# The down projections of three feed-forward blocks computed as seven Strassen products in three segments

## The edit

Both factors of a down projection are cut into quadrants: the tokens into an early and a late half of 256, the output columns into two halves of 512, and the hidden width, segment by segment, into an upper and a lower half. The segments are 6, 8 and 8 blocks of 128 long, so that a half has m = 3, 4 and 4. In each segment the eight quadrant products are replaced by seven (the form with four sums of weights, T1 to T4, and four sums of tokens, S1 to S4). The weight side of each product is split in two parts, A and B, that pass through the four slots. VectorE makes the weight sums (`down_t`), the token sums (`down_sum`), the token rests (`token_lo`) and the weight rests of 3 of 14 parts (`part_lo`); GpSimd makes the other 11; ScalarE rounds all of them and copies PSUM banks twice a segment. After each segment VectorE adds the four quadrants of the result into SBUF (`add_out`). Quadrants of the early tokens are finished first in the last segment, and their norms follow while the late ones are computed. The same pattern replaces the down stage at the end of the kernel. Several semaphores are merged.

```diff
+SEGMENTS = ((0, 3), (6, 4), (14, 4))
+PARTS = 14
+(DP1A, DP1B, DP7A, DP6A, DP6B, DP7B, DP5A, DP5B, DP4A, DP4B, DP3A, DP3B, DP2A, DP2B) = range(1, PARTS + 1)
+PART_PRODUCT = ("P1", "P1", "P7", "P6", "P6", "P7", "P5", "P5", "P4", "P4", "P3", "P3", "P2", "P2")
+PART_HALF = (0, 1, 0, 0, 1, 1, 0, 1, 0, 1, 0, 1, 0, 1)
+DVE_PARTS = (DP5B, DP4B, DP3A)
+POOL_PARTS = tuple(p for p in range(1, PARTS + 1) if p not in DVE_PARTS)
+(DT3A, DT3B, DT2A, DT2B, DT1A, DT1B, DT4A, DT4B) = range(1, 9)
+(DS3, DS1, DS2, DS4) = range(1, 5)
...
-DOWN_SUBS = [2] * 7 + [1, 1] + [2] * 3
-assert sum(DOWN_SUBS) == KF
+assert sum(2 * _m for _k, _m in SEGMENTS) == KF
...
+        early, late = slice(0, HALF), slice(HALF, SEQ)
+        D11, D12, D21, D22 = at2(24576, 4, CW), at1(0, 4, CW), at1(4096, 4, CW), at2(26624, 4, CW)
+        d_t34, d_t2 = at2(11264, 4, CW), at2(22528, 4, CW)
+        PART_SOURCE = {"P1": D11, "P7": d_t34, "P6": d_t2, "P5": D12, "P4": d_t34, "P3": D22, "P2": D21}
...
+        def part_slot(s, part):
+
+            return (part + 1) % 4 if s % 2 == 0 else (part + 3) % 4
...
+        def down_banks(s):
+
+            return [(0, 2, 4)[(n + s) % 3] for n in range(3)]
...
-                    with pool.Fori(0, 2) as chunk:
-                        for lap3 in range(3):
-                            lo_lap(stage, LAP0[stage] + chunk * 3 + lap3, lap3)
+                    for s in range(SEGS):
+                        e = SEGS * int(stage[-1]) + s
+                        for part in POOL_PARTS:
+                            r, n = part_slot(s, part), len(part_ks(s, part))
+                            pool.wait_ge(dp_hi, PARTS * e + part)
+                            nc.gpsimd.tensor_tensor(w_lo[:, r, 0:n, :], part_source(s, part),
+                                                    w_hi[:, r, 0:n, :].bitcast(F32), ALU.subtract).then_inc(dp_lo_pool, 1)
...
+            def part_hi(d, s, part):
+
+                e, r, n = SEGS * d + s, part_slot(s, part), len(part_ks(s, part))
+                wait_source(act, e, PART_PRODUCT[part - 1], PART_HALF[part - 1])
+                if s == 0 and part <= 4:
+                    act.wait_ge(u_used, last_unit(d) + (P6_AT, P2_AT, P5_AT, P4_AT)[part - 1])
+                else:
+                    act.wait_ge(dp_used, PARTS * e + part - 4)
+                nc.scalar.activation(w_hi[:, r, 0:n, :], part_source(s, part), ACT.Copy).then_inc(dp_hi, 1)
+
...
+                for s in range(SEGS):
+                    part_hi(d, s, DP6A)
+                    token_hi(d, s, "P6")
+                    part_hi(d, s, DP6B)
+                    token_hi(d, s, "P5")
+                    bank_copy(d, s, 1)
+                    part_hi(d, s, DP7B)
+                    part_hi(d, s, DP5A)
+                    token_hi(d, s, "P4")
+                    token_hi(d, s, "P3")
+                    part_hi(d, s, DP5B)
+                    bank_copy(d, s, 2)
+                    part_hi(d, s, DP4A)
+                    part_hi(d, s, DP4B)
+                    part_hi(d, s, DP3A)
+                    token_hi(d, s, "P2")
+                    part_hi(d, s, DP3B)
+                    if s == SEGS - 1 and next_stage:
+                        upper_squares(0)
+                    part_hi(d, s, DP2A)
+                    if s < SEGS - 1:
+                        token_hi(d, s + 1, "P1")
+                    part_hi(d, s, DP2B)
+                    if s < SEGS - 1:
+                        part_hi(d, s + 1, DP1A)
+                        part_hi(d, s + 1, DP1B)
+                        token_hi(d, s + 1, "P7")
+                        part_hi(d, s + 1, DP7A)
...
-                def h_rest(k):
-                    dve.wait_ge(h_hi, KF * f + k + 1)
-                    V.tensor_tensor(ht_lo[:, k, :], H[:, k, :], ht_hi[:, k, :].bitcast(F32), ALU.subtract).then_inc(h_lo, 1)
...
+            def down_t(d, s, which):
...
+                    ins = V.tensor_tensor(d_t34[:, ks, :], D22[:, ks, :], D12[:, ks, :], ALU.subtract)
...
+                    ins = V.tensor_tensor(d_t2[:, ks, :], d_t34[:, ks, :], D11[:, ks, :], ALU.add)
...
+                    ins = V.tensor_tensor(D12[:, ks, :], D12[:, ks, :], D11[:, ks, :], ALU.subtract)
...
+                    ins = V.tensor_tensor(d_t34[:, ks, :], D21[:, ks, :], d_t2[:, ks, :], ALU.subtract)
...
+            def down_sum(d, s, name):
...
+                    ins = V.tensor_tensor(out_, hidden_part(s, "A11"), hidden_part(s, "A21"), ALU.subtract)
...
+                    ins = V.tensor_tensor(out_, hidden_part(s, "A21"), hidden_part(s, "A22"), ALU.add)
...
+                    ins = V.tensor_tensor(out_, d_s_f["S1"][:, 0:m, :], hidden_part(s, "A11"), ALU.subtract)
...
+                    ins = V.tensor_tensor(out_, hidden_part(s, "A12"), d_s_f["S2"][:, 0:m, :], ALU.subtract)
...
+            def token_lo(d, s, product):
...
+                dve.wait_ge(dk_hi, 7 * e + TOKENS_AT[product])
+                V.tensor_tensor(lo[:, 0:m, :], src, hi[:, 0:m, :].bitcast(F32), ALU.subtract).then_inc(dk_lo, 1)
+
+            def part_lo(d, s, part):
+
+                e, r, n = SEGS * d + s, part_slot(s, part), len(part_ks(s, part))
+                dve.wait_ge(dp_hi, PARTS * e + part)
+                V.tensor_tensor(w_lo[:, r, 0:n, :], part_source(s, part), w_hi[:, r, 0:n, :].bitcast(F32),
+                                ALU.subtract).then_inc(dp_lo_dve, 1)
+
+            def down(d, next_stage):
...
+                def quadrant(s, n):
+                    return PS[:, down_banks(s)[(2, 1, 2, 0)[n - 1]]:down_banks(s)[(2, 1, 2, 0)[n - 1]] + 2, :]
+
+                def add_out(s, n):
+                    e = SEGS * d + s
+                    dve.wait_ge(dp_used, PARTS * e + (DP5B, DP4B, DP3B, DP2B)[n - 1])
+                    if s == 0 and next_stage:
+
+                        dve.wait_ge(dk_lo, 7 * e + (1 if n == OUT22 else 7))
+                        V.tensor_copy(y[n - 1], quadrant(s, n)).then_inc(d_out, 1)
+                    else:
+                        if s:
+                            dve.wait_ge(d_out, out_at(d, s - 1, n))
+                        V.tensor_tensor(y[n - 1], quadrant(s, n), y[n - 1], ALU.add).then_inc(d_out, 1)
+
...
+                for s in range(SEGS):
+                    final = s == SEGS - 1
+                    down_t(d, s, DT1A)
+                    down_t(d, s, DT1B)
+                    if s:
+                        add_out(s - 1, OUT11)
+                    down_sum(d, s, "S4")
+                    token_lo(d, s, "P6")
+                    token_lo(d, s, "P5")
+                    down_t(d, s, DT4A)
+                    token_lo(d, s, "P4")
+                    token_lo(d, s, "P3")
+                    down_t(d, s, DT4B)
+                    part_lo(d, s, DP5B)
+                    if final:
+                        add_p7(OUT22)
+                        add_p7(OUT21)
+                    part_lo(d, s, DP4B)
+                    part_lo(d, s, DP3A)
+                    if final:
+                        last_pair(OUT22)
+                        if next_stage:
+                            gained(0)
+                    else:
+                        add_out(s, OUT22)
+                    token_lo(d, s, "P2")
+                    if final:
+                        break
+                    down_sum(d, s + 1, "S3")
+                    down_sum(d, s + 1, "S1")
+                    add_out(s, OUT21)
+                    down_sum(d, s + 1, "S2")
+                    token_lo(d, s + 1, "P1")
+                    add_out(s, OUT12)
+                    token_lo(d, s + 1, "P7")
+                    for which in (DT3A, DT3B, DT2A, DT2B):
+                        down_t(d, s + 1, which)
+                if next_stage is None:
+                    last_tile(0)
+                    last_tile(1)
+                    last_pair(OUT12)
+                    last_tile(2)
+                    last_tile(3)
+                    return
+                n = BY_HALF[next_stage]
+                base(0)
+                begin(0)
+                begin(1)
+                end(0)
+                end(1)
+                norm_tile(n, 0)
+                norm_tile(n, 1)
+                last_pair(OUT12)
+                gained(1)
+                half_lo(next_stage, 0, range(4))
+                base(1)
+                begin(2)
+                begin(3)
+                half_lo(next_stage, 0, range(4, KD))
+                end(2)
+                end(3)
+                norm_tile(n, 2)
+                norm_tile(n, 3)
+                half_lo(next_stage, 1, range(KD))
 
...
+                    else:
+                        down_t(f, 0, DT3A)
+                        down_t(f, 0, DT3B)
+                        token_lo(f, 0, "P1")
...
-                for k in range(10):
-                    h_rest(k)
+                down_sum(f, 0, "S3")
+                down_sum(f, 0, "S1")
                 unit_h(UNITS - 1)
-                for k in range(10, KF):
-                    h_rest(k)
```

(170 more changed lines are left out.)

455 lines of the change are left out of this document (353 added, 102 removed).

## The program it belongs to

```python
SEQ = 512; D_MODEL = 1024; DEPTH = 2
D_FF = ((8 * D_MODEL // 3 + 255) // 256) * 256
...
    for l in range(DEPTH):
        ...
        h = rms_norm(x, ffn_pre_g[l])
        y = (jax.nn.silu(h @ w_gate[l]) * (h @ w_up[l])) @ w_down[l]
        x = x + rms_norm(y, ffn_post_g[l])
...
    hn = rms_norm_2(h, norm2_g)
    ffn = (jax.nn.silu(hn @ w_gate) * (hn @ w_up)) @ w_down
    return h + ffn
```

## Where the time went without the edit

| | before |
|---|---|
| time, median of 3 runs | 2081.0 us |
| time of the profiled execution's span | 2078.5 us |
| TensorE matmul busy | 2042.8 us (98%) |
| TensorE weight load busy | 1782.4 us (86%) |
| VectorE busy | 1231.9 us (59%) |
| ScalarE busy | 942.5 us (45%) |
| GpSimd busy | 562.7 us (27%) |

### One profiled run, no edit

How to read it: one execution, slowest core, us unless ns; L and a number is a source line. 1 busy time by engine, 2 the same in 40 slices (tenths; PEclk the granted TensorE clock), 3 DMA queues, 4 the chain that set the end, 5 groups by cost and what they waited for, 6 DMA issues and landing times.

```text
span 2078.5 us, 31236 instructions
## 1 busy us (share of the span) xinstructions
PE 2042.8 (98%) x12414; PEld 1782.4 (86%) x12414; DVE 1231.9 (59%) x1825; ACT 942.5 (45%) x1579; POOL 562.7 (27%) x422
## 2 busy tenths in 40 slices
PE   7999999999999999999999999999999999999999
PEld 6876799999887886789999887888888889999987
DVE  6957458776305657458776305477566436777700
ACT  4347454445324237554455325455543524545511
POOL 3401220001544301230000643444565431000252
PEclk9999999999999999999999999999999999999999
DMA  5310023232333310033232322221211322333232
GB/s 196 122 51 20 23 92 122 89 116 92 112 92 101 122 41 12 32 92 113 91 122 89 115 91 60 83 59 54 63 56 56 112 81 82 105 99 122 76 117 71
DMA packets 129019, 178.85 MB, mean 86 GB/s; under 512 B 10035, under 2 KB 77934, under 8 KB 128878
## 3 DMA queue, kind: packets, MB, share of 16 engines
q1 hardware_dynamic: 128286, 175.24, 26.6%
q10 hardware_dynamic: 592, 1.64, 0.2%
HBM read 174.76 MB, written 2.10 MB: 85 GB/s over the span
## 4 chain that ended last, share of the span: by engine, by line
PE 43%; issue 42%; POOL 8%; DVE 5%; ACT 2%; DMA 0%; POOLq 0%; DVEq 0%; ACTq 0%
PE PS L1967 10%; PE PS L1969 10%; PE PS L1968 10%; POOL w_lo L701 7%; PE PS L2283 2%; PE PS L2320 2%; PE PS L2474 1%; PE PS L2259 1%; DVE nmax L1561 1%; PE PS L2436 1%; PE PS L2449 1%; PE PS L2021 1%; PE PS L2225 1%; PE PS L2290 0%; PE PS L1973 0%
## 5 line engine op out<-in xcount | busy, mean ns | idle before, releaser
L701 POOL TENSOR_TENSOR w_lo<-R,w_hi 128x1024 fp32r<-128x1024 f32 (+1 forms) x152 | 368.5, 2434 | 1103.8 <-ACT w_hi L796 1044.5
L1967 PE MATMUL PS<-xt_hi,w_hi 128*128 128x256 f32 (+1 forms) x1216 | 367.9, 303 | 0.0
L1969 PE MATMUL PS<-xt_hi,w_lo 128*128 128x256 f32 (+1 forms) x1216 | 361.3, 297 | 0.0
L1968 PE MATMUL PS<-xt_lo,w_hi 128*128 128x256 f32 (+1 forms) x1216 | 361.2, 297 | 0.0
L1967 PE MATMUL PS<-w_hi,xt_hi 128*128 128x512 f32 x848 | 343.6, 405 | 6.9 <-DVE xt_lo L1329 4.0
L1969 PE MATMUL PS<-w_hi,xt_lo 128*128 128x512 f32 x848 | 331.5, 391 | 0.0
L1968 PE MATMUL PS<-w_lo,xt_hi 128*128 128x512 f32 x848 | 331.1, 390 | 0.0
L796 ACT ACTIVATE w_hi<-R 128x1024 fp32r<-128x1024 f32 (+1 forms) x164 | 166.4, 1026 | 318.0 <-PE PS L1969 317.9
L1968 PEld LDWEIGHTS PS<-xt_lo,w_hi 128*128 128x128 f32 x1216 | 232.8, 191 | 6.9 <-issue 1.0
L1967 PEld LDWEIGHTS PS<-xt_hi,w_hi 128*128 128x128 f32 x1216 | 232.8, 191 | 6.8 <-issue 1.0
L1969 PEld LDWEIGHTS PS<-xt_hi,w_lo 128*128 128x128 f32 x1216 | 232.7, 191 | 6.6
(11 more groups left out here) (326 smaller groups left out, 3787.1 us busy)
## 6 DMA issues: line engine op xcount, KB each, us to landing
R<-in_w_in SPq DMA_DIRECT2D x40, 512.0 KB, 3.8
R<-in_w_down SPq DMA_DIRECT2D x40, 512.0 KB, 3.3
UW<-in_w_gate SPq DMA_DIRECT2D x36, 512.0 KB, 4.0
UW<-in_w_up SPq DMA_DIRECT2D x36, 512.0 KB, 5.0
raw<-in_w_in SPq DMA_DIRECT2D x36, 512.0 KB, 3.6
R<-in_w_out SPq DMA_DIRECT2D x24, 512.0 KB, 3.4
R<-in_w_ffn_down SPq DMA_DIRECT2D x20, 512.0 KB, 3.4
UW<-in_w_ffn_gate SPq DMA_DIRECT2D x18, 512.0 KB, 3.9
```

The lines of the kernel that those rows point to most:

```text
L701: nc.gpsimd.tensor_tensor(w_lo[:, r, 0:subs, :], raw_of(stage, lap)[:, r, 0:subs, :], w_hi[:, r, 0:subs, :].bitcast(F32), ALU.subtract).th ...
L1967: mm(out_, a_hi, b_hi, start=start, stop=False, **kw)
L1968: mm(out_, a_hi, b_lo, start=False, stop=False, **kw)
L1969: return mm(out_, a_lo, b_hi, start=False, stop=stop, **kw)
```

## On the chip

The edit cost 5.9% of the run time.

The kernel became slower: 2203.05 us (median of 4, 2202.54 to 2204.83) against 2080.78 us before, a ratio of 1.059 with a 95% interval of 1.0575 to 1.0605. That is 122 us. The forecast was 2122 us, with a range up to 2165 us.

The account below looks back on a forecast made before the run. TensorE was taken to bound the down stages; 15 us a stage saved, but GpSimd and VectorE taking turns (74 + 70 = 144 us) makes stages about 134 instead of 120 us, 42 us slower in all: 2122 us, range 2040 to 2165.

Parts of the forecast that it names:

- The gain: Down stages: 462 matmuls for each projection in place of 528; the 66 saved worth 15 us a stage, 45 us in all.
- the time a stage needs if the two take turns: Down stages: GpSimd and VectorE exclude each other, 144 us needed; a stage takes some 135 to 140 us instead of 120.
- 74 us of GpSimd: Down stages: GpSimd's 11 parts a segment, 28 operations at 2.4 us and 5 at 1.29 us, take 74 us a stage.
- 74 us of VectorE, entered as 70: Down stages: VectorE's sums, rests and three parts, about 61 operations of 1.22 us, 74 us; put into the sum as 70.
- 10 us made beforehand: Down stages: about 10 us of the 144 us is done before TensorE comes to it.
- 5 us of matmuls behind the last operation: Down stages: 5 us of matmuls follow the last GpSimd or VectorE operation, added to the stage.
- overlap: Down stages: ScalarE and PSUM work beside, exclusion perhaps not full; brings a stage to about 134 us, 42 us slower in all.
- The forecast's rival: Down stages: exclusion only partial, parts made ahead, TensorE keeps pace; 45 us less some 5 us of waits, 2041 us; faster 0.27.

## Looking back

### Why the direction was right and the size was not

**The main cause.** The kernel is 122 us slower because two-input operations of VectorE and the subtractions of GpSimd, both reading SBUF, exclude each other. The change put some 75 us of the one and 74 us of the other into each stretch of 105 us of matmuls. VectorE's 128x1024 operation takes 1.21 us with GpSimd idle and 2.2 to 3.4 us with it at work, GpSimd's 3.26 instead of 2.4. In the first down stage the 63 sums and rests of VectorE took 116.5 us where the shortest of the same shapes come to 75.1, and GpSimd's 32 subtractions 98.7 us in place of 71.6. VectorE's 15 adds and copies out of PSUM took 16.0 us, as long as their shortest. TensorE then waits 3.9 to 11.4 us in each segment for the token rest of one product, P6: what rounding leaves over of a sum of hidden activations. It stands late in VectorE's queue. With GpSimd's subtractions cut to an eighth of the columns the kernel took 2073.2 us, 130 us less. With GpSimd just as long at work but only writing (three fills a part, 83 us a stage) it took 2065.9 us. With all weight rests moved to VectorE it took 2134.6 us, 68 us less, though that engine then did more. With only that token rest placed earlier in VectorE's queue it took 2184.2 us, 19 us less, so the order is a small part. That the exclusion is the cause is shown.

The page "SBUF — State Buffer" of the Trainium skill, section "Who interferes with whom", states just this rule: a VectorE instruction with two SBUF inputs contends with a GpSimd instruction that reads SBUF, not with one that only writes it. The runs agree: 2.2 to 3.4 us against 1.22 us beside a fill. The copy out of PSUM, 1.21 us beside a working GpSimd, fits the same section, by which an instruction with at most one SBUF input outside the two-port modes is not held up.

**The gain was sized well.** The prediction valued the 66 matmuls that go in each stage at 15 us. With GpSimd only filling, the stages took 110.4, 110.3 and 108.9 us in place of 123.1, 123.2 and 120.6, some 12 to 13 us less, with about 3 us of waits for that token rest left in each. With GpSimd's subtractions cut short they took 110.5 to 113.5 us, some 10 us less.

**The step that failed: the time a stage needs if the two take turns.** That the two would take turns was right; what a stage then takes was sized too low. The prediction added 74 us of GpSimd and 74 us of VectorE, entered as 70, to 144 us. It took off 10 us made beforehand, added 5 us of matmuls behind the last operation, and took off a few us more for overlap, for which it gave no number, to arrive at 134 us in place of 120, a loss of 14 us a stage. The runs show losses of 37.0, 37.2 and 29.7 us, with stages of 160.1, 160.4 and 150.3 us. Four things were left out or sized wrong.

- The work made beforehand. VectorE had done 4 us of its sums and rests when the first down stage began, not 10.
- The rest of VectorE's queue. The 74 us are its operations with two inputs in SBUF alone. In the first two stages it also carries 16 us of adds and copies out of PSUM and some 16 us more, mostly for the norms of the next stage. GpSimd doesn't hold up those out of PSUM, but they stand before the sums and rests that TensorE waits for. The third stage has only 2 us of the latter, and its loss is 7 us smaller; that the one explains the other wasn't tried.
- The two engines don't stay busy in turns. A weight part has only four slots to go through. When TensorE waited for P6's token rest it freed no slot, ScalarE rounded no further part, and GpSimd then sat idle for 11.7 us of a 55 us segment. The 144 us, less what is made beforehand, were about the least that the two need (where they alternate, a pair of their operations took 3.3 to 3.4 us), and the prediction went below it.
- The clock. Each of the nine waits for P6's token rest, the longest 11.4 us, was followed by 6 to 13 matmuls at half speed (granted clock 0.50 around the one of 10.0 us). Together with those behind shorter waits they make 39 steps of 0.43 us in place of 0.227 in the first stage, about 8 us, and 8 to 10 us in each of the two others. The mean clock of the run fell from 1.000 to 0.969. The prediction had no term for it.

How the surplus splits between these four was not measured, but for the clock.

**A term that was missing: the hand-over to the next stage.** Behind the first and second down projection another 9.9 and 9.8 us are lost. This is not the contention: with GpSimd's subtractions cut short it stayed, at 11.3 and 11.7 us. TensorE's transposes of the early tokens, and its wait for the fourth of the next stage's weight slots, in the kernel after:

```profile
673.70 1.97 PE L2498 MATMUL PS<-ident,R 128*128 128x128 f32 x8 [5.12 <-DVE R L1539]
...
695.17 0.80 PE L2444 MATMUL PS<-w_hi,xt_hi 128*128 128x512 f32 x1 [6.17 <-POOL w_lo L832]
```

GpSimd may begin that slot's subtraction only when all four token tiles are updated. Before, it began 10.0 us after the first transposes (646.31 against 636.35 us). After the change it began 18.9 us after them (692.57 against 673.70), and as much with short subtractions. It stood behind the two-step norms of the late tokens and ScalarE's rounding of the slot, which was placed behind these norms. That this order is the cause is read from the trace and wasn't tried. It is also where the gain went without the contention: of 31 us won in three stages with short subtractions 23 were given back here, and of 37 us with the fills 23.

**The other side.** The forecast's rival was 2041 us, with only partial exclusion and TensorE at its pace. Even with the exclusion taken away the kernel came to 2066 us at best. The 23 us at the hand-over are nearly all of what lies between.

### What to carry to other kernels

Before work is spread over VectorE and GpSimd, add up the time of all operations of VectorE with two inputs in SBUF and of all of GpSimd that read it, as if one engine did them. The sum is about the least that the stage needs. Here it was 39 us above the 105 us of matmuls, and the stages of the first two layers took 50 us more than with the exclusion taken away. Then add what else stands in VectorE's queue. A part moved from GpSimd to VectorE can then make the kernel faster even where VectorE looks like the fuller engine. And where TensorE is the bound, a product scheme that saves an eighth of its matmuls has to be paid out of the idle time of the others, waits of TensorE of the length seen here cost that length and some slow matmuls after, and the order at the seam to the next stage should be priced by itself.

### What the hardware showed that was not expected

- GpSimd's fill of 128x1024 f32 took 0.96 us and its subtraction of the same size 2.4 us. Three fills in a row left VectorE's operations at 1.22 us.
- Cutting GpSimd's subtraction to 128x128 made it 0.46 us alone but 0.91 us in the mean in the first down stage, where it had to wait for VectorE's operations; the means of those of VectorE's 128x1024 groups that were held up went from 1.22 to between 1.26 and 1.43 us.
- The clock also fell around a wait of 5.25 us (527.3 to 532.5 us): 0.59 in the window that holds most of it, and seven slow steps behind it.

```profile
528.00:536.00 8.00, 3.48 (x8) 2.81 (x9) 7.97 (x5) 4.75 (x7) 8.00 (x4) 0.59 0.41 133
```
